# A four-buffer input load and a new unit order in the hyena groups of a hybrid encoder layer

### What does this kernel compute?

```python
def rmsnorm(x, g):
    r = x * lax.rsqrt(jnp.mean(x * x, axis=-1, keepdims=True) + EPS)
    return r * g

def short_conv(z, w, b):            # width 3, centred, along the tokens
    zp = jnp.pad(z, ((0, 0), (1, 1), (0, 0)))
    return sum(zp[:, k:k + L] * w[k] for k in range(3)) + b

def hyena_mixer(p, conv_w, conv_b, ...):
    pc = short_conv(p, conv_w, conv_b)
    x1, x2, v = jnp.split(pc, 3, axis=-1)
    filt = hyena_filters(L, ...)     # sin-FFN over positions, times a decay
    z = x1 * bidir_fft_conv(v, filt[:, 0, 0], filt[:, 0, 1], skip[0])
    return x2 * bidir_fft_conv(z, filt[:, 1, 0], filt[:, 1, 1], skip[1])

# in the layer
xn = rmsnorm(h, g_pre_mix)
p = xn @ w_in                        # 4608 columns: gated MLP, hyena, gates
...                                  # mixers, merge, squared-ReLU FFN
```

### What does the change do?

In stage one the tile of x gets four buffers in place of two, at another place in SBUF (free until group `v` writes there); the scaled tile keeps two, and the throw-away output of the square moves to an existing buffer. The load and statistics of a tile (`s1_a1`) are issued two steps ahead, its scaling (`s1_a2`) one step ahead as before. In a hyena group the units go through all four channel blocks for the first half of the tokens and then for the second half; the edge matmuls move from the start of the group to behind the matmuls of unit 0, and the evictions of unit 0 come after them.

```diff
--- before.py
+++ after.py
@@ -332,18 +332,22 @@
             P.last_w[("st", c)] = P.last_w["stats"]
 
         O_S1 = 170 * KB
-        xt_v = [view("xt%d" % b, O_S1 + b * 4 * KB, [128, D], F32) for b in range(2)]
-        xs_v = [view("xs%d" % b, O_S1 + 8 * KB + b * 2 * KB, [128, D], BF16) for b in range(2)]
-        junk1 = view("junk1", O_S1 + 12 * KB, [128, D], BF16)
-        def s1_a(i):
-            b = i % 2
+        xt_v = [view("xt%d" % b, O_ZTOK + b * 4 * KB, [128, D], F32) for b in range(4)]
+        xs_v = [view("xs%d" % b, O_S1 + b * 2 * KB, [128, D], BF16) for b in range(2)]
+        junk1 = junk3_t[:]
+
+        def s1_a1(i):
+            b = i % 4
             P.dma("sync", lambda e, i=i, b=b: e.dma_start(out=xt_v[b], in_=x[i * 128:(i + 1) * 128, :]),
                   writes=["xt%d" % b])
             col = stc(S_SS1 + i)
-            act(junk1, xt_v[b], AF.Square, reads=["xt%d" % b], writes=[stk(S_SS1 + i), "junk1"], accum=col)
+            act(junk1, xt_v[b], AF.Square, reads=["xt%d" % b], writes=[stk(S_SS1 + i), "junk3"], accum=col)
             rsqrt_col(col, 1.0 / D, stk(S_SS1 + i))
-            stt("vector", xs_v[b], xt_v[b], col, gpmRow, ALU.mult, ALU.mult,
-                reads=["xt%d" % b, stk(S_SS1 + i), "rowP1"], writes=["xs%d" % b])
+
+        def s1_a2(i):
+            b = i % 4
+            stt("vector", xs_v[i % 2], xt_v[b], stc(S_SS1 + i), gpmRow, ALU.mult, ALU.mult,
+                reads=["xt%d" % b, stk(S_SS1 + i), "rowP1"], writes=["xs%d" % (i % 2)])
 
         def s1_b(i):
             b = i % 2
@@ -353,10 +357,14 @@
             cp("scalar", xnT[:, :, i * 128:(i + 1) * 128], psT(6, 8), reads=[("ps", 6)], writes=[("xnT", i)])
 
         def s1_gen():
-            s1_a(0)
+            s1_a1(0)
+            s1_a1(1)
+            s1_a2(0)
             for i in range(NT):
+                if i + 2 < NT:
+                    s1_a1(i + 2)
                 if i + 1 < NT:
-                    s1_a(i + 1)
+                    s1_a2(i + 1)
                 s1_b(i)
                 yield
 
@@ -403,28 +411,38 @@
             if after_wb is not None:
                 after_wb()
             ekey = ("ps", 7)
-            for cb in range(4):
-                for k in range(8):
-                    mm(PS[:, 7, 2 * cb:2 * cb + 2], wb[:, k, cb * 128:(cb + 1) * 128], xnT[:, k, 1023:1025],
-                       k == 0, k == 7, reads=[("wb_" + tag, cb // 2), ("xnT", 7), ("xnT", 8)], writes=[ekey],
-                       signal=(k == 7 and cb == 3))
-            def main(unit):
-                cb, half = unit // 2, unit % 2
-                gcb = (col0 - 1024) // 128 + cb
-                w0c = colp[:, C_W0 + gcb:C_W0 + gcb + 1]
-                w1c = colp[:, C_W1 + gcb:C_W1 + gcb + 1]
-                w2c = colp[:, C_W2 + gcb:C_W2 + gcb + 1]
-                bc = colp[:, C_CB + gcb:C_CB + gcb + 1]
+
+            def edges():
+                for cb in range(4):
+                    for k in range(8):
+                        mm(PS[:, 7, 2 * cb:2 * cb + 2], wb[:, k, cb * 128:(cb + 1) * 128], xnT[:, k, 1023:1025],
+                           k == 0, k == 7, reads=[("wb_" + tag, cb // 2), ("xnT", 7), ("xnT", 8)], writes=[ekey],
+                           signal=(k == 7 and cb == 3))
+
+            pairs_of = {}
+
+            def main_mm(unit):
+                half, cb = unit // 4, unit % 4
                 wkey = ("wb_" + tag, cb // 2)
-                edge = PS[:, 7, 2 * cb:2 * cb + 2]
                 s = next_pair()
-                pkey = pk(s)
+                pairs_of[unit] = s
                 for tg2 in range(2):
                     t0 = half * 1024 + tg2 * 512
                     for k in range(8):
                         mm(PS[:, 2 * s + tg2, :], wb[:, k, cb * 128:(cb + 1) * 128], xnT[:, k, t0:t0 + 512],
                            k == 0, k == 7, reads=[wkey] + xnT_keys(t0 // 128, t0 // 128 + 4),
                            writes=[("ps", 2 * s + tg2)])
+
+            def main_ew(unit):
+                half, cb = unit // 4, unit % 4
+                gcb = (col0 - 1024) // 128 + cb
+                w0c = colp[:, C_W0 + gcb:C_W0 + gcb + 1]
+                w1c = colp[:, C_W1 + gcb:C_W1 + gcb + 1]
+                w2c = colp[:, C_W2 + gcb:C_W2 + gcb + 1]
+                bc = colp[:, C_CB + gcb:C_CB + gcb + 1]
+                edge = PS[:, 7, 2 * cb:2 * cb + 2]
+                s = pairs_of[unit]
+                pkey = pk(s)
                 p = pspair(s)
                 b = unit % 3
                 pc, ob = pcv[b], obv[b]
@@ -456,7 +474,10 @@
 
             for unit in range(9):
                 if unit < 8:
-                    main(unit)
+                    main_mm(unit)
+                    if unit == 0:
+                        edges()
+                    main_ew(unit)
                 if unit >= 1:
                     trans(unit - 1)
 
```

### What did one profiled run look like?

How to read it: one execution, slowest core, us unless ns; L and a number is a source line. 1 busy time by engine, 2 the same in 40 slices (tenths; PEclk the granted TensorE clock), 3 DMA queues, 4 the chain that set the end, 5 groups by cost and what they waited for, 6 DMA issues and landing times.

```text
span 2020.0 us, 22247 instructions; the slowest of 8 cores (1974.8 to 2020.0 us)
## 1 busy us (share of the span) xinstructions
PE 1740.4 (86%) x7792; PEld 769.4 (38%) x7792; DVE 617.8 (31%) x983; ACT 529.6 (26%) x860; POOL 44.1 (2%) x56
## 2 busy tenths in 40 slices
PE   1129998999988999999678996999789799799798
PEld 0012233444433344444233443344334344344343
DVE  2344226334442002443341433334401302203202
ACT  3333334000011000000034553222353262362351
POOL 3000000000000000000000001000100000000000
PEclk9999999999998888999898997899989999899899
DMA  9970001112213531221313225622671341231321
GB/s 176 135 112 21 32 26 48 63 63 84 84 42 98 174 125 63 84 81 66 83 29 103 105 84 120 94 27 22 117 186 53 94 136 43 85 125 42 115 94 42
DMA packets 83170, 170.35 MB, mean 84 GB/s; under 512 B 21143, under 2 KB 53911, under 8 KB 74519
## 3 DMA queue, kind: packets, MB, share of 16 engines
q1 hardware_dynamic: 35000, 138.27, 20.2%
q0 software_dynamic: 48064, 30.67, 12.5%
HBM read 187.01 MB, written 20.97 MB: 103 GB/s over the span
## 4 chain that ended last, share of the span: by engine, by line
PE 79%; DMA 10%; DVE 5%; ACT 3%; issue 2%; DVEq 0%; SPq 0%; ACTq 0%; POOL 0%; POOLq 0%
PE ps L253 78%; DMA arena<-x 6%; DVE arena L275 4%; DMA arena<-w_in 3%; ACT arena L262 2%; PE ps L257 1%; DVE arena L279 1%; ACT junk L264 1%; DMA arena<-TI 0%; ACT arena L264 0%; DMA arena<-wff_bf_scratch 0%; ACT stats L262 0%; ACT arena L283 0%; DVEq L66 0%; DVE arena L271 0%
## 5 line engine op out<-in xcount | busy, mean ns | idle before, releaser
L253 PE MATMUL ps<-arena 128*128 128x512 bf16 (+3 forms) x7152 | 1669.4, 396 | 62.5 <-DMA arena<-w_in 32.2
L253 PEld LDWEIGHTS ps<-arena 128*128 128x128 bf16 (+2 forms) x7152 | 723.2, 104 | 965.0 <-issue 290.5
L279 DVE TENSOR_TENSOR arena<-ps,arena 128x512 f32<-128x512 f32 x256 | 167.5, 685 | 381.4 <-PE ps L253 317.6
L257 PE MATMUL ps<-ident_sb,arena 128*128 128x128 bf16 x576 | 57.0, 250 | 199.8 <-DVE arena L275 138.4
L262 ACT ACTIVATE arena<-ps,colp_sb 128x1024 f32<-128x1024 f32 x24 | 28.9, 1206 | 671.8 <-PE ps L253 649.1
L288 DVE RECIPROCAL stats<-stats 128x1 f32<-128x1 f32 x80 | 13.0, 163 | 550.1 <-ACT stats L262 550.1
L279 DVE TENSOR_TENSOR arena<-arena 128x512 bf16<-128x512 f32 (+3 forms) x204 | 157.2, 774 | 68.1 <-DMA arena<-x 47.3
L262 ACT ACTIVATE arena<-ps 128x512 bf16<-128x512 f32 (+1 forms) x208 | 124.3, 597 | 137.8 <-PE ps L253 122.2
L257 PEld LDWEIGHTS ps<-ident_sb,arena 128*128 128x128 bf16 x576 | 43.5, 112 | 224.9 <-issue 218.5
L275 DVE SCALAR_TENSOR_TENSOR arena<-ps,colp_sb,arena 128x64 bf16<-128x64 f32 (+2 forms) x200 | 102.9, 515 | 72.9 <-ACT arena L262 53.5
L262 ACT ACTIVATE ps<-ps 128x512 f32<-128x512 f32 x128 | 74.5, 582 | 74.5 <-PE ps L253 74.5
(11 more groups left out here) (37 smaller groups left out, 166.1 us busy)
## 6 DMA issues: line engine op xcount, KB each, us to landing
arena<-TF SPq DMA_DIRECT2D x32, 1024.0 KB, 5.6
arena<-TI SPq DMA_DIRECT2D x32, 1024.0 KB, 5.4
arena<-wff_bf_scratch SPq DMA_DIRECT2D x64, 512.0 KB, 3.3
arena<-x SPq DMA_DIRECT2D x32, 512.0 KB, 12.6
wff_bf_scratch<-w_ff POOLq DMA_DIRECT2D x16, 512.0 KB, 89.1
arena<-w_ff POOLq DMA_DIRECT2D x8, 1024.0 KB, 29.3
out<-arena SPq DMA_DIRECT2D x16, 512.0 KB, 3.0
hsd_scratch<-arena SPq DMA_DIRECT2D x32, 128.0 KB, 1.7
```

Source lines behind the costliest of these rows:

```text
L253: return P.op("tensor", lambda e: e.matmul(o, lhsT, rhs, start=start, stop=stop), reads=reads, writes=writes, signal=signal)
L257: return P.op("tensor", lambda e: e.transpose(o, in_, ident[:]), reads=list(reads) + ["ident"], writes=writes, signal=signal)
L279: return P.op(eng, lambda e: e.tensor_tensor(out=o, in0=in0, in1=in1, op=op), reads=reads, writes=writes)
```

### What were the times without the change?

| quantity | value |
|---|---|
| time, median of 2 runs | 2010.67 us (1998.48 to 2022.86) |
| profiled execution | 2021.8 us |
| span of its slowest core (core 1) | 2020.0 us |
| spans of the 8 cores | 1974.8 to 2020.0 us |
| mean granted TensorE clock, core 1 / all cores | 0.950 / 0.950 to 0.969 |
| TensorE busy (matmuls) | 1740.4 us, 86% |
| VectorE / ScalarE busy | 617.8 us / 529.6 us |
| TensorE busy in the first 50 us / from 50 to 100 us / from 100 to 140 us | 8.66 us / 8.91 us / 7.80 us |
| DMA rate in the same three stretches | 177 / 134 / 145 GB/s |
| DMA rate from 140 to 180 us | 14 GB/s |

### What did the forecast say?

It took the kernel to wait for loads of x in stage one. Savings of 40 us there, 5 us in x2 and about 1.5 us each in v and x1 sum to 48 us, less 5 us: 1968 us, range 1945 to 1998.

### What happened to the run time?

Change in run time: -2.2%.

| quantity | before | after |
|---|---|---|
| time, median | 2022.32 us (10 runs) | 1970.90 us (11 runs) |
| ratio after / before | | 0.978 (95% interval 0.973 to 0.983) |
| the same two kernels on another chip, medians | 1999.91 us | 1968.21 us |
| ratio there | | 0.984 (0.983 to 0.986) |
| span of the profiled slowest core | 2020.0 us (core 1) | 1973.5 us (core 5) |

The predicted 1968 us was met; that the gain is over 2% is not settled by the first interval, and on the other chip it is 1.6%.

The account below looks back on a forecast made before the run.

Parts of the forecast that it names:

- the 43 us: Whole kernel: the saving forecast, 48 us summed over stage one and the hyena groups, with 5 us taken off.
- That more loads in flight bring x faster: Stage one: about three loads out in place of two should raise the rate of x; each took 14.9 us.
- that nothing behind it is always full: Stage one: loads landing almost together after 13 to 17 us look like latency behind conversion traffic, not an always-full queue.
- 40 us for stage one: Stage one: three tiles per cycle of some 19 us bring its end from about 145 to about 105 us.
- the filters behind it move forward whole: Filter chain after stage one: takes as long as before and simply starts earlier.
- The 123 us of waiting for x: Chain of waits before: 6.1% of the 2020.0 us span on loads of x, all in the first 140 us.
- 5 us for group x2: Group x2: unit 0 runs inside the 8.44 us weight wait, and the first transposes' 1.39 us wait goes.
- 1.5 us each for v and x1: Hyena groups v and x1: they have their weights already and gain about 1.5 us each.
- 5 us off for contention and a lower clock: Whole kernel: 5 us deducted for stores and x loads hindering each other and a slightly lower granted clock.
- That the clock would be slightly lower: Whole kernel: slightly lower granted clock, within the 5 us deduction; the slower case had 2% less, about 2045 us.
- the 3.6 us: Group x2: time forecast for unit 0's 16 matmuls inside the wait for the second half of the weights.

### Why was the prediction right, and where its terms were off?

The forecast of 1968 us was met by the measured 1970.9 us, and by 1968.2 us on a second chip. So close a hit is partly luck: the prediction took 43 us off 2010.67 us, the middle of two runs 24 us apart, and against the undisturbed kernel before (1998.5 and 1999.9 us) that base was 11 to 12 us too high and the 43 us were 11 to 15 us too many. The two errors nearly cancel. The main cause is the one it named: stage one waits less for its tiles of x. With the new loading alone, and the hyena groups left as they were, the kernel went from 2004.4 to 1978.4 us (ratio 0.987), and the stage's last copy from 142 to 150 us down to 108 to 124 us.

- **That more loads in flight bring x faster: right; that nothing behind it is always full: not so.** The prediction took loads that land close together 13 to 17 us after their issue for a latency, and set that against a queue that is always full. With two, four and eight buffers (from four to eight nothing else was changed) the median load took 14.9, 14.9 and 17.0 us from issue to landing, and the fifteenth of the 16 loads had landed at 139, 97 and 68 us on the slowest core. But the 16 DMA engines were busy for 90% or more of every 4 us from 8 to 124 us in all three: x took a larger share of full engines, and the weight conversion beside it ended at 134, 139 and 142 us. The cause of those 15 us is the weight conversion on the software queue: with it held back until the stage was over, a load took 3.8 us, and even two buffers ended the stage at 89 to 94 us (1950.7 us in all). The Trainium skill, DMA: Bandwidth & Descriptors, section Queues, rings and completion order, says that each DMA engine goes round robin between its queues, a packet at a time; these runs agree as far as a load beside the other queue's packets took 14.9 us and one without them 3.8 us; the turns themselves are not seen in the traces.
- **40 us for stage one: too much.** It was reckoned as three tiles per 19 us, with the end at 105 us. Three tiles per wait is right, but on the slowest core the waits start 20 to 24 us apart, and sixteen tiles leave the last one over: there it alone cost a wait of 17 us. The eight cores of the profiled run began the stage's last copy at 113 to 128 us, and the term measured by itself is 26 us. That the filters behind it move forward whole was right: from that copy to their last matmul it takes 164.4 us, 164.0 us before. The 123 us of waiting for x that the prediction put into the first 140 us were 109 us there; the rest are three short waits after 1600 us.
- **5 us for group x2 and 1.5 us each for v and x1: the first right, the rest nothing.** The new unit order alone gave 3 us (ratio 0.9985, interval 0.9972 to 0.9997). In x2 the first unit's matmuls run inside the wait for the second half of the weights, and the group takes 3 to 6 us less. In v the first eviction waits on VectorE for two reciprocals of 6.57 us together that TensorE's order can't move, and in x1 the edge matmuls had already stood in a wait for the DFT's last products; there the units run 0.4 us longer than before. What each group contributes to the 3 us was not measured by itself.
- **5 us off for contention and a lower clock: no run measures it.** The two parts together are worth 29 us by the runs that took them singly, and 32 us (0.984) was measured for both on a chip where the kernel before took 2000 us, so putting them together cost nothing; what the loads cost the stores is inside the 26 us.
- **That the clock would be slightly lower: hardly seen, and a larger step the other way.** The undisturbed cores had a mean granted clock of 0.964 to 0.969 before and 0.962 to 0.966 after. But in the first comparison the kernel before was at 2022 us, and its trace has cores 0 and 1 at a granted clock of 0.81 from 633 to 794 us, in the first inverse DFT, with core 1 ending 23 us after the slowest undisturbed core; the kernel after showed no such stretch in the two runs traced. Where the kernel before took 1998 to 2000 us the same change measures 28 to 32 us, or 1.4 to 1.6%, less than 2%. So, as far as one trace of the longer runs can tell, the 51 us between the medians of the first comparison are some 28 us of the mechanism and 24 us of the clock of two cores, which the prediction didn't have.

What stays open is whether the change makes that stretch rarer. On two other chips the undisturbed runs of the kernel before took 1997.5 to 2005.7 us with no core's mean granted clock under 0.960, so it isn't a property of its code alone; in one run after the change cores 2 and 3 had a mean granted clock of 0.95 and the time was 1988.6 us. No run here was made to provoke it.

### What carries over to other kernels?

When loads share the DMA engines with a large background transfer, count their depth by their latency under that transfer: here about 15 us per tile against about 4 us alone, so that the copy of the stage's last tile began at 145 us with two buffers, 116 us with four and 88 us with eight (medians over the cores), and at 91 us with two when the background transfer started one stage later. Look first whether that transfer can wait: moved behind the stage, it gave 1950.7 us with the two old buffers, where four buffers beside it gave 1968.2 us on the same chip. Count the cycles with the remainder: sixteen tiles in groups of three have a last group of one that pays a whole latency. Before crediting a reorder, look at what the engine behind it is doing at that moment: work that already stands in another wait can't be hidden again.

### What did the runs show of the hardware?

A pair of cores can be held at a granted clock of 0.81 for 161 us of dense matmuls (609 matmuls against 730 on a core at 1.00), while the two other cores of the same die stay at 1.00. The Trainium skill, TensorE: Matmul & The Clock Gate, Part 1, tells of a current limit at 13/16 of full clock, which is 0.81, for a whole die; here the traced execution shows that level on two of its four cores, so the measurement differs from the page in that. That this limit is what set the 0.81 here is not shown.

The time of a 512 KB load beside a converting transfer, on DMA engines that were over 90% busy, hardly depended on how many loads were out: 14.9 us at the median with two and with four buffers, 17.0 us with eight, 13 to 25 us for the first eight out at once, and 24 us for a last load that was out alone.

After an idle of 9.73 us TensorE's clock was at its lower level, 1.2 GHz, when group x2 began; the row is of the kernel after, core 5 (stretch, length; busy us and count of TensorE, its weight loads, VectorE, ScalarE and GpSimd; then the granted clock as a share of 2.4 GHz, the DMA share and GB/s):

```profile
958.00:964.00 6.00, 5.89 (x15) 2.05 (x16) 0.00 (x0) 0.00 (x0) 0.00 (x0) 0.50 1.11 374
```

So the first unit's 16 matmuls took about 6 us inside the wait and not the 3.6 us that the prediction took for them; as the second half of the weights landed at 965.8 us, it cost nothing there.
